# Sums of squares in a mixer's output stage: rows added on VectorE ahead of the product with ones

### What is the reference?

```python
def rms_norm(x, g):
    x32 = x.astype(jnp.float32)
    inv = lax.rsqrt(jnp.mean(x32 * x32, axis=-1, keepdims=True) + EPS)
    return (x32 * inv * g.astype(jnp.float32)).astype(x.dtype)
...
        attn = sliding_window_sink_attention(q, k, v, attn_sinks[l], rel_bias_table)
        conv = gate_b * causal_short_conv(gate_c * u, conv_w[l])  # (B,S,CONV_DIM)
        mixed = jnp.concatenate([rms_norm(attn, attn_out_norm[l]),
                                 rms_norm(conv, conv_out_norm[l])], axis=-1)
        x = x + mixed @ w_out[l]
        # macaron half-step FFN after mixing
        x = x + 0.5 * swiglu(rms_norm(x, ffn2_norm[l]), ffn2_w_gate[l], ffn2_w_up[l], ffn2_w_down[l])
```

### What does the change do?

The squares of the mixer's output rows are added on VectorE, in place and in bf16, in groups: rows 0 to 3 and 4 to 7 of tile 0, rows 0 to 3 and 4 to 6 of tile 1, with row 7 of tile 1 alone. TensorE multiplies one buffer of each group with ones, so five products a half stand for sixteen; they stand after the second and sixth row of the tiles and, for the last two, in the first products of the feed-forward. For each of the two tiles of the convolution, VectorE adds the squares of four chunks two by two, and two products stand for four.

```diff
--- before.py
+++ after.py
@@ -84,6 +84,16 @@
     return [("m" if f == 1 else "f", st, t, o) for o, t in (ROWS_LAST if (st, f) == (1, 2) else ROWS)]
 
 
+GROUPS = {0: ((0, 1, 2, 3), (4, 5, 6, 7)), 1: ((0, 1, 2, 3), (4, 5, 6), (7,))}
+
+def group_of(st, t, o):
+    g = [g for g in GROUPS[t] if o in g][0]
+    return ("2", st, t, g[0]), ("2", st, t, g[-1])
+
 def row_twos(st, f):
 
     rows = down_rows(st, f)
@@ -449,6 +459,13 @@
         SQ_AT = {name: i for i, name in enumerate(SQ)}
         SECOND = {b: a for st in range(2) for f in (1, 2) for a, b in row_twos(st, f)}
         FIRST = {a: b for b, a in SECOND.items()}
+        def summed(what, st, t):
+            if what == "2":
+                return [("2", st, t, g[0]) for g in GROUPS[t]]
+            rows = summed_rows(st, 1 if what == "m" else 2) if what in "mf" else SQ
+            return [n for n in rows if n[:3] == (what, st, t)]
         SL_AT = {(st, f): {name: i for i, name in enumerate(silus(st, f))} for st in range(2) for f in (1, 2)}
 
         def sl_of(st, f, *name):
@@ -489,7 +506,7 @@
 
             def ones_row(name):
                 what, st, t, o = name
-                rows = [n for n in (summed_rows(st, 1 if what == "m" else 2) if what in "mf" else SQ) if n[:3] == name[:3]]
+                rows = summed(what, st, t)
                 if name == rows[0]:
                     if what == "m":
                         pw.wait_ge(*(at(DVE, "add2", st, 1, 2, t) if st else (at(DVE, "ah", NPAIR - 1) if t else at(ACT, "rs", 0, "1", 0))))
@@ -499,7 +516,10 @@
                         pw.wait_ge(*at(DVE, "add2", 0, 2, 2, t))
                     else:
                         pw.wait_ge(*(at(DVE, "add2", 1, 2, 2, t) if st else at(ACT, "rs", 1, "1", t)))
-                pw.wait_ge(*(at(DVE, "two", *name) if name in FIRST else at(ACT, "sq", *name)))
+                if what == "2" and group_of(st, t, o)[1] != name:
+                    pw.wait_ge(*at(DVE, "added", *group_of(st, t, o)[1]))
+                else:
+                    pw.wait_ge(*(at(DVE, "two", *name) if name in FIRST else at(ACT, "sq", *name)))
                 pe.matmul(ps[6 + t], lhsT=ones[:], rhs=sq[SQ_AT[name] % NSQ][:], start=(name == rows[0]),
                           stop=(name == rows[-1])).then_inc(*did(PE, "ones", *name))
 
@@ -623,7 +643,7 @@
                     product(st, f, j, c, 2, SPLIT_C[j][c], False)
                 one(0, 0)
                 if f == 2:
-                    ones_row(("2", st, 1, 6))
+                    ones_row(("2", st, 1, 4))
                 one(0, 1)
                 if f == 2:
                     ones_row(("2", st, 1, 7))
@@ -902,9 +922,9 @@
                 def conv_stat(t):
                     if t == 0:
                         pw.wait_ge(*at(DVE, "normz", st, 7))
-                    pw.wait_ge(*at(ACT, "csq", st, t))
-                    for i in range(4):
-                        inst = pe.matmul(ps[6 + t], lhsT=ones[:], rhs=hq[:, t, i, :], start=(i == 0), stop=(i == 3))
+                    pw.wait_ge(*at(DVE, "cadd", st, t))
+                    for i in range(2):
+                        inst = pe.matmul(ps[6 + t], lhsT=ones[:], rhs=hq[:, t, i, :], start=(i == 0), stop=(i == 1))
                     inst.then_inc(*did(PE, "stat", st, "c", t))
 
                 def out_half(t, o, half):
@@ -976,12 +996,15 @@
                     out_half(0, o, 1)
                     if o == 3:
                         conv_stat(1)
-                    if o >= 2:
-                        ones_row(("2", st, 0, o - 2))
+                    if o == 5:
+                        ones_row(("2", st, 0, 0))
                 for o in range(8):
                     out_half(1, o, 0)
-                    ones_row(("2", st, 0, 6 + o) if o < 2 else ("2", st, 1, o - 2))
                     out_half(1, o, 1)
+                    if o == 1:
+                        ones_row(("2", st, 0, 4))
+                    if o == 5:
+                        ones_row(("2", st, 1, 0))
 
             def ffn(st, f):
                 if (st, f) == (0, 1):
@@ -1021,7 +1044,10 @@
                 i = SQ_AT[name]
                 if i >= NSQ:
                     old = SQ[i - NSQ]
-                    aw.wait_ge(*(at(DVE, "two", *SECOND[old]) if old in SECOND else at(PE, "ones", *old)))
+                    if old[0] == "2" and group_of(*old[1:])[0] != old:
+                        aw.wait_ge(*at(DVE, "added", *old))
+                    else:
+                        aw.wait_ge(*(at(DVE, "two", *SECOND[old]) if old in SECOND else at(PE, "ones", *old)))
                 if what == "2":
                     aw.wait_ge(*at(DVE, "xout", st, t, o))
                 elif what == "1":
@@ -1040,7 +1066,7 @@
                                scale=-0.5).then_inc(*did(ACT, "rs", st, what, t))
 
             def last_row(what, st, t):
-                return [n for n in (summed_rows(st, 1 if what == "m" else 2) if what in "mf" else SQ) if n[:3] == (what, st, t)][-1]
+                return summed(what, st, t)[-1]
 
             def row_roots(what, st, t):
                 roots(st, what, t, 6 + t, 512, 1.0 / D, "ones", *last_row(what, st, t))
@@ -1712,6 +1738,21 @@
                     dve.scalar_tensor_tensor(out=anb[:, lb % 2, :], in0=atmp[:, lb % 2, :], scalar=sm[lb % 2][:, 2:3], in1=gattn[:],
                                              op0=ALU.mult, op1=ALU.mult).then_inc(*did(DVE, "anb", st, lb))
 
+                def conv_added(t):
+                    vw.wait_ge(*at(ACT, "csq", st, t))
+                    dve.tensor_tensor(out=hq[:, t, 0:2, :], in0=hq[:, t, 0:2, :], in1=hq[:, t, 2:4, :],
+                                      op=ALU.add).then_inc(*did(DVE, "cadd", st, t))
+                def added(t, b):
+                    a = group_of(st, t, b)[0]
+                    b = ("2", st, t, b)
+                    vw.wait_ge(*(at(ACT, "sq", *a) if b[3] == a[3] + 1 else at(DVE, "added", *b[:3], b[3] - 1)))
+                    vw.wait_ge(*at(ACT, "sq", *b))
+                    sa, sb = sq[SQ_AT[a] % NSQ], sq[SQ_AT[b] % NSQ]
+                    dve.tensor_tensor(out=sa[:], in0=sa[:], in1=sb[:], op=ALU.add).then_inc(*did(DVE, "added", *b))
                 def conv_normed(t):
                     vw.wait_ge(*at(ACT, "rs", st, "c", t))
                     for i in range(4):
@@ -1762,6 +1803,8 @@
                 for lb, (i, t) in CONV_STEPS:
                     if st == 0 and t == 0:
                         conv_gated_halo(i)
+                    if lb == 9:
+                        conv_added(0)
                     if lb < 8:
                         biased(lb, 0)
                         biased(lb, 1)
@@ -1775,18 +1818,29 @@
                     conv_out(i, t)
                 for o in range(4):
                     out_add(0, o)
-                    if o:
+                    if o == 0:
+                        conv_added(1)
+                    else:
                         pair_sums(st, 2, 0, ((4,), (5,), (6,))[o - 1])
                 conv_normed(1)
                 for o in range(4, 8):
                     out_add(0, o)
+                    if o == 4:
+                        for b in (1, 2, 3):
+                            added(0, b)
+                for b in (5, 6):
+                    added(0, b)
                 pair_sums(st, 2, 0, (2,))
+                rows = 0
                 for o in range(8):
                     out_add(1, o)
-                    if o >= 2:
-                        normed(st, "2", 0, o - 2)
-                for kc in range(6, 8):
-                    normed(st, "2", 0, kc)
+                    for t, b in {0: ((0, 7),), 3: ((1, 1),), 4: ((1, 2), (1, 3)), 6: ((1, 5),)}.get(o, ()):
+                        added(t, b)
+                    for _ in range((0, 0, 0, 1, 1, 1, 2, 2)[o]):
+                        normed(st, "2", 0, rows)
+                        rows += 1
+                normed(st, "2", 0, 7)
+                added(1, 6)
 
             def lead_split(st, f):
                 what = str(f)
```

### What did one profiled run look like?

How to read it: one execution, slowest core, us unless ns; L and a number is a source line. 1 busy time by engine, 2 the same in 40 slices (tenths; PEclk the granted TensorE clock), 3 DMA queues, 4 the chain that set the end, 5 groups by cost and what they waited for, 6 DMA issues and landing times.

```text
span 1116.5 us, 17884 instructions; the slowest of 8 cores (1111.7 to 1116.5 us)
## 1 busy us (share of the span) xinstructions
PE 1088.0 (97%) x5829; PEld 506.8 (45%) x5829; DVE 780.0 (70%) x1477; ACT 497.5 (45%) x871; POOL 92.5 (8%) x174
## 2 busy tenths in 40 slices
PE   7999999999999999999999999999999999999995
PEld 3555555554444444444444444444444444444442
DVE  5776668648765886659579777774775687666955
ACT  4544442124775554446135444311477455444212
POOL 1000000100000010100110010010100000000100
PEclk9999999999999999999999999999999999999998
DMA  8574473565421367852654666657542126554264
GB/s 205 93 123 78 79 148 57 79 98 98 77 39 20 57 108 157 165 91 39 104 84 77 130 138 136 136 103 119 98 77 38 34 43 114 88 101 73 38 100 151
DMA packets 35466, 105.85 MB, mean 95 GB/s; under 512 B 3632, under 2 KB 11952, under 8 KB 34864
## 3 DMA queue, kind: packets, MB, share of 16 engines
q0 software_dynamic: 28752, 82.85, 45.3%
q1 hardware_dynamic: 6192, 20.78, 5.9%
q10 hardware_dynamic: 432, 1.07, 0.3%
HBM read 179.14 MB, written 8.39 MB: 168 GB/s over the span
## 4 chain that ended last, share of the span: by engine, by line
PE 88%; DVE 4%; DMA 3%; issue 2%; ACT 2%; DVEq 0%; POOL 0%; ACTq 0%; SPq 0%; POOLq 0%
PE psall L539 45%; PE psall L762 21%; PE psall L787 10%; PE psall L920 5%; DMA w_sb<-wf 2%; PE psall L503 2%; PE psall L593 1%; DMA x_sb<-xs 1%; DVE w_sb L1360 1%; PE psall L710 1%; PE psall L867 1%; PE psall L853 1%; DVE x_sb L1652 1%; PE psall L898 1%; PE psall L802 1%
## 5 line engine op out<-in xcount | busy, mean ns | idle before, releaser
L539 PE MATMUL psall<-hq_sb,w_sb 128*128 128x512 bf16 x1344 | 311.2, 379 | 3.3 <-DVE u_sb L1471 1.5
L539 PE MATMUL psall<-ht_sb,w_sb 128*128 128x512 bf16 x1008 | 237.0, 379 | 0.6
L539 PEld LDWEIGHTS psall<-hq_sb,w_sb 128*128 128x128 bf16 x1344 | 130.1, 98 | 165.9 <-issue 13.6
L1360 DVE TENSOR_TENSOR w_sb<-w_sb 128x512 bf16<-128x512 bf16 (+1 forms) x528 | 180.6, 409 | 26.1 <-PE psall L593 14.2
L1471 DVE TENSOR_TENSOR u_sb<-psall,u_sb 128x512 f32<-128x512 f32 x168 | 114.9, 688 | 102.1 <-ACT u_sb L1008 99.1
L1008 ACT ACTIVATE u_sb<-psall 128x512 f32<-128x512 f32 x168 | 100.3, 597 | 147.8 <-PE psall L539 109.2
L762 PE MATMUL psall<-a_sb,w_sb 128*128 128x512 bf16 x704 | 158.6, 379 | 1.1 <-DMA w_sb<-wf 0.8
L539 PEld LDWEIGHTS psall<-ht_sb,w_sb 128*128 128x128 bf16 x1008 | 97.0, 98 | 120.4 <-issue 8.1
L1031 ACT ACTIVATE sq_sb<-x_sb 128x512 bf16<-128x512 f32 x112 | 68.5, 626 | 174.1 <-DVE x_sb L1543 137.9
L1916 POOL DMA_DIRECT2D w_sb<-wf x133 | 74.6, 561 | 819.7 <-PE psall L539 482.5
L1543 DVE SCALAR_TENSOR_TENSOR x_sb<-psall,x_sb 128x512 f32<-128x512 f32 x100 | 68.5, 688 | 89.3 <-PE psall L762 88.9
(11 more groups left out here) (124 smaller groups left out, 842.1 us busy)
## 6 DMA issues: line engine op xcount, KB each, us to landing
w_sb<-wf POOLq DMA_DIRECT2D x117, 512.0 KB, 7.2
w_sb<-wm POOLq DMA_DIRECT2D x16, 768.0 KB, 10.6
x_sb<-xs SPq DMA_DIRECT2D x14, 512.0 KB, 7.2
w_sb<-wf POOLq DMA_DIRECT2D x16, 384.0 KB, 9.8
outT<-x_sb SPq DMA_DIRECT2D x12, 512.0 KB, 3.8
eb_sb<-biasT SPq DMA_DIRECT2D x2, 1024.0 KB, 11.4
mk_sb<-maskT SPq DMA_DIRECT2D x2, 1024.0 KB, 14.6
outT<-x_sb SPq DMA_DIRECT2D x8, 256.0 KB, 4.0
```

Of the source, the lines that this page charges most:

```text
L539: inst = pe.matmul(ps[bank], lhsT=w[:, wi, k * 128:(k + 1) * 128], rhs=hb[:, q, k, :], start=(start and k == 0), stop=(k == 3), skip_group ...
L1360: return dve.tensor_tensor(out=out, in0=a, in1=b, op=op)
```

### How fast was the old version?

| what | number |
|---|---|
| time, median of 3 runs | 1118.0 us (1117.74 to 1118.25) |
| the profiled execution's own time | 1118.1 us |
| its span, slowest core | 1116.5 us (cores 1111.7 to 1116.5) |
| TensorE busy | 1088.0 us (97%) |
| VectorE busy | 780.0 us (70%) |
| ScalarE busy | 497.5 us (45%) |
| products with ones of rows (L503) | 88 |
| products with ones of the convolution (L907) | 16 |
| granted TensorE clock in the output stages | 1.00 |

### What was expected?

The prediction took TensorE, busy 97% of the span, to bound the kernel. Waits of 5.7 us less 2.8 us saved, in two stages, add 5.8 us: 1123.6 us, range 1119.5 to 1127.0.

### Faster or slower?

The edit cost 1.2% of the run time.

The changed kernel took 1131.23 us (median, 1131.02 to 1131.85) against 1117.87 us before: a ratio of 1.0118, 95% interval 1.0106 to 1.0130, so 13.4 us slower. The forecast was 1123.6 us, with 1127.0 as its upper bound.

The account below looks back on a forecast made before the run.

Parts of the forecast that it names:

- The saving: Output stages with convolution: 11 of 16 row sums and 4 of 8 convolution products fall away per stage; 30 products, 6.5 us.
- the first convolution chunk: Its part, 0.4 us a stage, counted as nothing: its new add must fit between its squares and sums.
- The two waits: TensorE waits each stage: sum of rows 0-3, 2.8 us; sum of rows 4-6 of tile 1, 2.5 to 3.2 us.
- both stages have them: 2 x (5.7 - 2.8) = 5.8 us more: Both stages: waits of 5.7 us less 2.8 us saved, with no later idle TensorE time to give them back; 5.8 us more.
- The other side that the prediction named: VectorE far enough ahead that both sums find adds done: products alone count, about 1111.5 us; faster by over 0.2%: 0.07.

### Why was the prediction wrong?

The main cause is as forecast in kind, but it was priced at less than half: two of the five sums of a half ask for squares that VectorE has not added yet, so TensorE stands still four times for 3.0 us (12.0 us of idle time in all); and after most of these waits its clock is lower for some us, which costs another 1.69 us each time, four times on the slowest core. The waits were priced, the lower clock was not.

- The saving, 30 products of 0.216 us or 6.5 us, was right, and so was counting the first convolution chunk as nothing: its sum waited 0.36 us for the new add, where two products fewer save 0.43. When only the places of three sums and of one add were changed, so that no sum came late by more than 0.3 us, the kernel took 1115.0 us, some 3 us less than the 1118.5 us of the kernel before in that batch. There the saving shows, less a wait of 0.72 us a half for the last output row's add.
- The two waits were forecast at 2.8 and 2.5 to 3.2 us a half; counted from starts, as the forecast did, they are 3.20 and 3.10 (idle times of 3.04 and 2.94 in the profile). That is 0.6 us a half more than the 5.7 us that were put into the sum. The reason given for each holds too: VectorE's order puts the adds behind the convolution's multiply, and behind three norms.
- The step that failed is the last one, "both stages have them: 2 x (5.7 - 2.8) = 5.8 us more": 5.7 us of waits less 2.8 us of saved products, in each half. It prices a wait at its own length and lets TensorE go on at its old pace. On the slowest core 12 products stood in the 4.2 us after the first wait, at a granted clock of 0.59. With the waits filled with 52 useless products the clock stayed at 1.00 and the kernel took 1126.3 us, 5.0 us less than the changed one, though both late sums still came as late in each half. So it is the idleness that lowers the clock: shown, not argued. The Trainium skill says the same in kind in "TensorE: Matmul & The Clock Gate", Part 1: an idle TensorE is throttled to 1.2 GHz and activity releases it; this trace agrees, with 0.59 and 0.61 granted behind the waits and 1.00 ahead of them.
- A smaller term was missing: about a quarter of a us a half. With the waits filled, the later sums of tile 0 and of tile 1 start 0.2 and 0.3 us after the products ahead of them end (28 from 356.06 at 0.216 end at 362.11, the sum starts at 362.29). There VectorE's adds are just late: they end at 362.14 and 369.57, 0.15 us ahead of the sums. Small delays of this kind are 0.49 us a half in all, against 0.23 in the kernel before.

The sum as measured, for one half from the first output product to the feed-forward's first product on `ht`: 42.83 before, - 2.81 for the 13 products that fall away in it, + 6.30 of delay at the two late sums (3.21 and 3.09 with the waits filled), + 0.26 of small delays (0.49 less 0.23) = 46.58 us; 46.6 was measured with the waits filled. With idle waits the same length was 48.3 or 49.97 us: one or two stretches of lower clock more, at 1.69 us each. The slowest core had two in each half: 49.97 + 49.82 - 42.83 - 42.77 = 14.2 us, of which 7.5 are the delays less the saving, where 5.8 was forecast, and 6.7 the lower clock, where nothing was. Of the 14.2 us, 13.4 show in the kernel's time. The rest of the run varies from core to core (the first half's output stage of the kernel before starts at 337.6 to 340.9 us), which I did not follow up.

The other side that the prediction named, both adds done in time and about 1111.5 us, was reached by no run: with the places of three sums and one add changed the kernel took 1115.0 us, 3.5 us above it.

### What carries over to other kernels?

A product with ones that is replaced by an add on another engine saves its 0.216 us only if the sum stands where that add is done: find the helper engine's place in its own order at that moment, and move the sum or the add until the wait is gone. Where a change makes a busy TensorE stand still for some 3 us, price the wait and also the slower products behind it, here 1.7 us in most cases. If such a wait can't be removed, filling it with products won back some 5 of 13.4 us here.

### What did the runs show of the hardware that was not expected?

The clock drop is not certain for a given wait. The same wait of 3.04 us, at the same place in the same execution, was followed by 28 products in 6.23 us on one core and 7.88 us on another; 23 of 32 waits were followed by a lower clock in the changed kernel, and 10 of 16 when only the first wait of each half was left. The slowest core sets the time: in the changed kernel the only two cores with all four drops were the two slowest, at 1129.4 and 1130.3 us. Behind the waits of 0.72 us, in the kernel with the changed places, none was seen: all eight cores had 1.00 through both stages.

Of VectorE: an add that needs the result of the add just ahead of it starts 0.11 to 0.17 us after that one's end in the timeline, so the chain of three adds for rows 0 to 3 took 1.55 us (355.17 to 356.72), not three times 0.42. The sum itself started 0.14 us after the chain's end (356.86). The forecast had 1.3 us for the chain and nothing behind it, which is most of what its first wait was short by.
